# The head of chunk 0 computed inside the last projection group of an RWKV-7 block on eight cores

### Which function is being tuned?

```python
xn = _rmsnorm(x, g_mix_pre)
proj = jnp.einsum('btd,de->bte', xn, w_in)
mixed = (ps + (ps_prev - ps) * mu_shift).astype(f32)          # token shift; r | k | v | xw | xa | xg
log_w = -jax.nn.softplus(-(decay_bias + jnp.tanh(xw) @ w_decay_up)) - 0.5
decay = jnp.exp(-jnp.exp(log_w))
a = jax.nn.sigmoid(iclr_bias + xa @ w_iclr_up)
kk = heads(k * k_k)
kk = kk / jnp.maximum(jnp.sqrt(jnp.sum(kk * kk, axis=-1, keepdims=True)), 1e-12)
k = k * (1.0 + (a - 1.0) * k_a)
s_new, o = _wkv_recurrence(wkv_prev.astype(f32), rh, wh, kh, vh, kk, ah)   # delta rule over 2048 tokens
...                                                            # gates, pooling mixer, output projections, SwiGLU
```

### What was edited?

A class `First` owns the tiles of the head and its constants, partly over x tiles of phase A. Nine constants and `wiclr` are loaded in phase A, behind the tenth weight slab; the features of chunk 0 are loaded in the fifth job of the last group. The head's steps are spread over the last ten jobs of that group. In phase B, chunk 0 starts with the running sums of the decays and the exponentials. In phase C some tiles move to the same space. The other lines of the diff follow from renamed tiles and banks.

```diff
--- before.py
+++ after.py
@@ -114,13 +114,55 @@
 JOBS = [(s, g) for g in range(NG - 1) for s in STATE] + [(s, NG - 1) for s in SLABS]
 
 
-def phase_a(nc, io, dr, spent):
+XPART = KB * WIDTH
+NEARLY_IN = 10
+
+
+class First(Scope):
+
+
+    def __init__(self, nc, ctx):
+        super().__init__(nc, ctx, "f")
+        with ExitStack() as over:
+            rounded = lambda name, shape: over.enter_context(nc.sbuf_tensor(name, shape, F32R))
+            self.xh, self.xl = rounded("f_xh", [P, KB, WIDTH]), rounded("f_xl", [P, KB, WIDTH])
+        with ExitStack() as over:
+            over.enter_context(nc.sbuf_tensor("f_below", [P, NGB * TO], F32))
+            self.mT = rounded("f_mT", [P, KB, 2, TO])
+        self.space = self.sb("space", [P, 3 * XPART + 2900])
+        self.pD = self.ps("pD", [P, 2, 512])
+        self.used = 4 * RB * P + H * P
+        self.ld = self.take(DR)
+        self.sq = self.take(RB * P).rearrange("p (b t) -> p b t", b=RB)
+        self.fm = self.take(NSH * P).rearrange("p (s t) -> p s t", s=NSH)
+        self.pc, self.cnt0 = (self.take(2 * P).rearrange("p (b t) -> p b t", b=2) for _ in range(2))
+        self.kk, self.ka, self.bicl = (self.take(RB) for _ in range(3))
+        self.hka, self.cka, self.hbicl = (self.take(RB) for _ in range(3))
+        self.hsel, self.wdec, self.wiclr, self.trip = (self.take(n) for n in (2, DR, DR, P + 1))
+        self.mask = self.take(4 * P).bitcast(U32).rearrange("p (w t) -> p w t", w=4)
+        self.lvl = self.take(5 * P // 2).bitcast(F16).rearrange("p (l t) -> p l t", l=5)
+        self.w1 = self.take(P // 2).bitcast(F16)
+        self.ident, self.tw, self.mhalf = (self.take(n) for n in (P, P, H))
+        self.rn = self.take(2 * H).rearrange("p (i h) -> p i h", i=2)
+        self.first_in, self.f_in = self.sem("first_consts"), self.sem("f_in")
+        self.S = {x: self.sem(x) for x in "hbs mhs tws kq sq tw ss z tz ld ssc rn rb rt kn a tha f ic km".split()}
+
+    def take(self, n):
+        self.used += n
+        return self.space[:, self.used - n:self.used]
+
+    def work(self, i):
+        return self.space[:, i * RB * P:(i + 1) * RB * P].rearrange("p (b t) -> p b t", b=RB)
+
+
+def phase_a(nc, io, dr, spent, first):
     with ExitStack() as ctx:
         m = Scope(nc, ctx, "a")
         wraw = m.sb("wraw", [P, NWRAW, KB, P])
         wh, wl = m.sb("wh", [P, NST, KB, P], F32R), m.sb("wl", [P, NST, KB, P], F32R)
-        xraw = m.sb("xraw", [P, KB, WIDTH])
-        xh, xl = m.sb("xh", [P, 2, KB, WIDTH], F32R), m.sb("xl", [P, 2, KB, WIDTH], F32R)
+        xraw = first.space[:, 2 * XPART:3 * XPART].rearrange("p (k t) -> p k t", k=KB)
+        xh = first.xh, m.sb("xh", [P, KB, WIDTH], F32R)
+        xl = first.xl, m.sb("xl", [P, KB, WIDTH], F32R)
         rstd = m.sb("rstd", [P, NG, 3])
         mhalf = m.sb("mhalf", [P, 3])
         diag = m.sb("diag", [P, WIDTH])
...
@@ -202,8 +248,17 @@
                 sp.dma_start(dst[:], io[name]).then_inc(cons, 16)
             for i in range(2, 10):
                 load_w(i)
+            for dst, name in ((first.kk, "kk"), (first.ka, "ka"), (first.bicl, "bicl"), (first.hsel, "hsel"), (first.wdec, "wdec"),
+                              (first.trip, "trip"), (first.mask, "mask"), (first.lvl, "lvl"), (first.w1, "w1")):
+                sp.dma_start(dst, io[name]).then_inc(first.first_in, 16)
+            sp.dma_start(first.wiclr[64:P], io["wiclr"]).then_inc(first.first_in, 16)
             for j, (s, g) in enumerate(JOBS):
                 t0, n = GROUPS[g]
+                if j == job0(NG - 1) + 4:
+                    sp.wait_ge(ss_done, done(NG - 1))
+                    for b in range(2):
+                        sp.wait_ge(stored[b], landed(n_stored(NST - 2 + (NST - 2 + b) % 2) - 1))
+                    sp.dma_start(fm[:, STATE[0]:19], dr["fm"][:, STATE[0]:19, 0:P]).then_inc(first.f_in, 16)
                 if j == job0(g) + 1 and g + 1 < NG:
                     sp.wait_ge(ss_done, done(g))
                     for p in range(KB // 2):
...
@@ -255,6 +310,18 @@
                 power(g)
             for i in range(NST, NSLAB):
                 lo_w(pool, i, wl_pool_done)
+            pool.memset(first.mhalf, -0.5).then_inc(S["mhs"], 1)
+            pool.wait_ge(first.first_in, landed(NEARLY_IN - 1))
+            pool.wait_ge(first.f_in, landed(0))
+            pool.wait_ge(proj_done, done(used(0) - 1))
+            pool.tensor_tensor(kn, fm[:, RB:2 * RB], first.kk[:, :, None].broadcast_to([P, RB, P]), ALU.mult).then_inc(S["kq"], 1)
+            pool.wait_ge(S["kq"], done(0))
+            pool.tensor_tensor(sq, kn, kn, ALU.mult).then_inc(S["sq"], 1)
+            pool.wait_ge(S["ssc"], done(0))
+            pool.wait_ge(S["mhs"], done(0))
+            pool.tensor_tensor(rn[:, 1], rn[:, 0], first.mhalf, ALU.pow).then_inc(S["rn"], 1)
+            pool.wait_ge(S["f"], done(0))
+            pool.tensor_tensor(km, km, fm[:, RB:2 * RB], ALU.mult).then_inc(S["km"], 1)
 
         @block.scalar
         def _(act):
...
@@ -289,8 +356,40 @@
                 hi_x(g, range(KB))
                 squares(g)
                 keep_row(g)
+            def head_in():
+                act.wait_ge(first.first_in, landed(NEARLY_IN - 1))
+                act.activation(first.hbicl, first.bicl, ACT.Copy, scale=0.5).then_inc(S["hbs"], 1)
+                act.activation(first.hka, first.ka, ACT.Copy, scale=0.5).then_inc(S["hbs"], 1)
+                act.activation(first.cka, first.ka, ACT.Copy, scale=-0.5, bias=1.0).then_inc(S["hbs"], 1)
+                act.wait_ge(first.f_in, landed(0))
+                act.activation(tw[0:64], fm[0:64, 18], ACT.Tanh).then_inc(S["tw"], 1)
+
+            def head_decay():
+                act.wait_ge(proj_done, done(used(0) - 1))
+                act.wait_ge(S["z"], done(0))
+                act.activation(ld.rearrange("p (c k) -> p c k", c=2), pD[:, :, 0:384], ACT.Tanh, scale=0.5).then_inc(S["tz"], 1)
+
+            def head_rates():
+                act.wait_ge(S["a"], done(0))
+                act.wait_ge(S["hbs"], done(2))
+                for b in range(RB):
+                    ins = act.activation(ic[:, b], pD[:, b // 3, b % 3 * P:b % 3 * P + P], ACT.Tanh, scale=0.5, bias=first.hbicl[:, b:b + 1])
+                ins.then_inc(S["tha"], 1)
+                act.wait_ge(S["tha"], done(0))
+                for b in range(RB):
+                    ins = act.activation(km[:, b], ic[:, b], ACT.Identity, scale=first.hka[:, b:b + 1], bias=first.cka[:, b:b + 1])
+                ins.then_inc(S["f"], 1)
+                act.wait_ge(S["f"], done(0))
+                act.activation(ic, ic, ACT.Copy, scale=0.5, bias=0.5).then_inc(S["ic"], 1)
+
             for j in range(used(0), len(JOBS)):
                 s, i = JOBS[j][0], j - used(0)
+                if j == last_job - 9:
+                    head_in()
+                if j == last_job - 6:
+                    head_decay()
+                if j == last_job - 3:
+                    head_rates()
                 if i + NST < NSLAB:
                     hi_w(act, i + NST)
                 if s >= NFM:
...
@@ -363,6 +462,27 @@
                 dve.wait_ge(dif_done, done(n_mixed(j)))
                 dve.scalar_tensor_tensor(out[:, b, 0:w], dif[:, 0:w], mu[:, s:s + 1], raw[:, b, 1:1 + w], ALU.mult, ALU.add).then_inc(mixed_done, 1)
 
+            def decays():
+                dve.wait_ge(S["tz"], done(0))
+                dve.tensor_scalar(ld, ld, LOGW / 2, LOGW / 2, ALU.mult, ALU.add).then_inc(S["ld"], 1)
+                dve.tensor_scalar(rn[:, 0], pD[:, 0, 384:384 + H], 1e-24, None, ALU.max).then_inc(S["ssc"], 1)
+
+            def inverse_norms():
+                dve.wait_ge(S["rn"], done(0))
+                dve.tensor_copy(be.rearrange("p b t -> p (b t)").rearrange("p (h d) -> p h d", h=H),
+                                rn[:, 1, :, None].broadcast_to([P, H, HD])).then_inc(S["rb"], 1)
+
+            def unit_keys():
+                dve.wait_ge(S["rt"], done(0))
+                for c in range(2):
+                    pv = pD[:, c, 0:384].rearrange("p (b t) -> p b t", b=3)
+                    kv = kn[:, 3 * c:3 * c + 3]
+                    ins = dve.scalar_tensor_tensor(kv, kv, -1.0, pv, ALU.mult, ALU.mult)
+                ins.then_inc(S["kn"], 1)
+
+            dve.memset(tw[64:P], 0.0).then_inc(S["tws"], 1)
+            dve.wait_ge(S["tws"], done(0))
+            dve.memset(tw[64:65], 1.0).then_inc(S["tws"], 1)
             dve.wait_ge(gain_in, landed(0))
             for k in range(KB):
                 lo_x(0, k)
...
@@ -385,6 +505,12 @@
                     mean_square(g)
                     diagonal(g)
                 evacuate(j)
+                if j == last_job - 6:
+                    decays()
+                if j == last_job - 4:
+                    inverse_norms()
+                if j == last_job - 1:
+                    unit_keys()
                 if g + 1 < NG:
```

(122 more changed lines are left out.)

76 lines of the change are left out of this document (32 added, 44 removed).

### Where does the old version spend its time?

The page is one execution under the profiler, slowest core; times in us unless marked ns, Lnnn a source line. Parts: engine busy times, 40 slices in busy tenths (PEclk is TensorE's granted clock), DMA queues, the critical chain, the costliest instruction groups (busy, mean ns, idle before and its releaser), DMA issues. The chain is left out here.

```text
span 1565.9 us, 34157 instructions; the slowest of 8 cores (1544.3 to 1565.9 us)
## 1 busy us (share of the span) xinstructions
PE 1360.1 (87%) x14185; PEld 1226.3 (78%) x14185; DVE 1011.9 (65%) x1986; ACT 671.4 (43%) x1268; POOL 407.1 (26%) x313
## 2 busy tenths in 40 slices
PE   5989999999947888888888888888887879899996
PEld 5979999999936776777667777777675659799996
DVE  4655555689237877777777787777656337577742
ACT  4210110132235656556665565566435214454531
POOL 1100000066213334333433344333243420200001
PEclk8979999999968999999999999999988759899998
DMA  5621221245330000000000000010000037265650
GB/s 165 189 79 51 84 69 48 74 129 177 104 107 19 23 24 23 24 23 20 6 24 23 24 24 24 24 35 11 30 8 1 8 118 231 84 203 182 211 167 28
DMA packets 81591, 113.40 MB, mean 72 GB/s; under 512 B 13536, under 2 KB 65120, under 8 KB 81440
## 3 DMA queue, kind: packets, MB, share of 16 engines
q1 hardware_dynamic: 81440, 111.23, 22.9%
HBM read 92.60 MB, written 18.61 MB: 71 GB/s over the span
## 5 line engine op out<-in xcount | busy, mean ns | idle before, releaser
L63 PE MATMUL a_pp<-a_xh,a_wh 128*128 128x384 f32 (+2 forms) x824 | 267.1, 324 | 15.2 <-DVE a_wl L182 10.6
L64 PE MATMUL a_pp<-a_xl,a_wh 128*128 128x384 f32 (+2 forms) x824 | 265.1, 322 | 0.0
L65 PE MATMUL a_pp<-a_xh,a_wl 128*128 128x384 f32 (+2 forms) x824 | 265.0, 322 | 0.0
L992 DVE TENSOR_TENSOR b_x<-b_pB,b_lvl 128x512 f16<-128x512 f32 (+1 forms) x246 | 157.8, 673 | 59.1 <-PE b_pB L1358 58.4
L63 PEld LDWEIGHTS a_pp<-a_xh,a_wh 128*128 128x128 f32 x824 | 161.6, 196 | 17.2 <-issue 11.6
L64 PEld LDWEIGHTS a_pp<-a_xl,a_wh 128*128 128x128 f32 x824 | 161.4, 196 | 0.0
L65 PEld LDWEIGHTS a_pp<-a_xh,a_wl 128*128 128x128 f32 x824 | 161.3, 196 | 0.0
L1616 DVE TENSOR_TENSOR c_wl<-k_masked,c_wh 128x1024 fp32r<-128x1024 f32 (+1 forms) x76 | 99.3, 1308 | 42.4 <-ACT c_wh L1573 40.5
L1358 PE MATMUL b_pB<-b_t,b_ph 128*128 128x128 f16 (+1 forms) x984 | 95.3, 220 | 34.8 <-DVE b_x L992 11.5
L1573 ACT ACTIVATE c_wh<-k_masked 128x1024 fp32r<-128x1024 f32 (+1 forms) x76 | 85.5, 1128 | 82.1 <-PE c_pb L65 33.2
L1358 PEld LDWEIGHTS b_pB<-b_t,b_ph 128*128 128x128 f16 (+1 forms) x984 | 59.6, 97 | 65.9 <-ACT b_t L823 28.3
(11 more groups left out here) (293 smaller groups left out, 3712.5 us busy)
## 6 DMA issues: line engine op xcount, KB each, us to landing
k_masked<-in_w_ffn_in SPq DMA_DIRECT2D x44, 512.0 KB, 4.6
a_wraw<-in_w_in SPq DMA_DIRECT2D x38, 512.0 KB, 4.7
b_fm<-s_fm SPq DMA_DIRECT2D x14, 832.0 KB, 5.0
k_masked<-in_w_ffn_out SPq DMA_DIRECT2D x16, 704.0 KB, 4.2
s_fm<-a_out SPq DMA_DIRECT2D x52, 192.0 KB, 1.9
a_xraw<-in_xT SPq DMA_DIRECT2D x16, 384.0 KB, 5.9
s_fm<-a_out SPq DMA_DIRECT2D x33, 128.0 KB, 1.7
k_masked<-in_w_branch SPq DMA_DIRECT2D x8, 512.0 KB, 6.2
```

Of the source, the lines that this page charges most:

```text
L63: pe.matmul(out, lhs[0], rhs[0], start=first, stop=False)
L64: pe.matmul(out, lhs[0], rhs[1], start=False, stop=False)
L65: return pe.matmul(out, lhs[1], rhs[0], start=False, stop=last)
L992: dve.tensor_tensor(x16[0:n, hs, 0:n], bank(pB, g % 2, n), lb, ALU.mult).then_inc(S["xm"], 1)
```

### What were the times without the change?

| | |
|---|---|
| three runs | 1567.55, 1564.34, 1631.92 us |
| profiled execution | 1567.81 us; span of the slowest core (core 6) 1565.9 us, of all cores 1544.3 to 1565.9 us |
| busy on core 6 | PE 1360.1 us (87%), DVE 1011.9 (65%), ACT 671.4 (43%), POOL 407.1 (26%) |
| granted TensorE clock, mean | 0.931 on core 6, 0.943 on core 0 |
| clearing of `masked` (DVE) | 7.74 us, 440.97 to 448.71 us |
| first constant and last constant of phase B issued | 438.12 and 449.18 us |

### Faster or slower?

Run time stayed within half a per cent, down by 0.43%.

The changed kernel took 1558.01 us in the median of its runs (the first kernel 1574.29 us over as many, with a lowest of 1564.34 against 1555.28 us). The ratio of paired runs is 0.9957, with a 95% interval of 0.994 to 0.9973: about 6.7 us less, between 4 and 9 us. Three of the first kernel's seven runs and one of the changed kernel's seven fell in a slower state of the chip (1602 us and above), and the ratio compares the others, so the difference is read from it and not from the two medians. Forecast were 1553 us, about 15 us less.

The account below looks back on a forecast made before the run. A serial start-up, not engine throughput, was taken as the bound: phase B starts about 6.5 us later, but the product of rates and keys moves from 468.86 to about 454 us, 15 us gained, giving 1553 us (range 1545 to 1563).

Parts of the forecast that it names:

- What the move takes out of phase B: Start of phase B: product of rates and keys moves from 468.86 to about 454 us, behind VectorE's clear; 15 us gained.
- The two small fills that left: Start of phase B: their removal offsets part of the clear's 6.5 us shift; it ends at 453 to 455 us.
- The core used for the estimate: Slowest core, whose projections end at 433.7 us and whose first product of rates and keys starts at 468.86 us.
- What the head adds to a full TensorE: Last projection group: 5.5 us of products at full clock plus 1 us wait for GpSimd's squares, about 6.5 us.
- The constants near the start: Phase A near the start: constant loads, a few microseconds of issues, fall where weights are loaded well ahead.
- The way to the other side: Phase A: several microseconds' wait at each of three insertions, plus weights delayed by early constants; together 20 us, giving 1572 us.

### Why the forecast of faster was right and its 15 us were not

The main cause of the measured gain of about 6.7 us: the head of chunk 0 (its unit keys, decays and rates), with the landing of its constants, no longer stands serially at the start of phase B. That takes 19.25 us out of the stretch from the clear of the masked tile to chunk 0's first product of rates and keys (26.90 to 7.65 us in the mean of the cores). More than half of that was paid back in phase A: 10.0 us in the last projection group (115.40 to 125.37 us), and 1.2 us ahead of it. With the three suspected parts of the payment removed at once (the load of chunk 0's features late, the sums one job later, the head's constants later) the kernel took 1549.95 us, a ratio to the first kernel of 0.9894 against the change's 0.9957.

How much of the 19.25 us a smaller change would have brought stays open. In the first kernel the head's first step, on GpSimd, waited for the last constant until 6.5 us behind the start of the clear, and the product came 20.4 us after that step. Loading the constants early alone, with the head left in phase B, was not tried.

The time of 1558 us lies in the forecast range of 1545 to 1563 us, but the gain was less than half of the 15 us. In the means of the cores the span fell by 7.0 us. The 8 us that are missing are these: the last group grew by 10.0 us instead of 6.5 us (3.5 us), the start of phase B was cut by 18.9 us instead of 21.5 us (2.6 us), the last group started 1.2 us later, where no delay was forecast, and what lies behind the product took 0.8 us more, which was not followed.

**What the move takes out of phase B: right, slightly too large.** The forecast was that the first product would be freed from the head's chain and be held by VectorE's clear of 7.74 us, with the last group 6.5 us longer; that is a cut of 21.5 us from the last evacuation on. Measured in the mean: 34.2 to 15.3 us, a cut of 18.9 us. That the clear ends last is shown: with half of it given to GpSimd the product came 2.6 us earlier and then waited for the exponentials. The two small fills that left bought nothing, since the clear still starts behind 1.87 us without a wait that the profile shows, and starts 0.35 us later behind the last evacuation. The core used for the estimate also had the longest start of the eight (35.1 us).

**What the head adds to a full TensorE: the failed step.** It was priced at 5.5 us of products (the durations that it was taken from give 5.2 us) and 1 us of waiting, 6.5 us in all, and 10.0 us were measured. The products themselves were right, rather too dear: where nothing disturbs them, the sums and decays take 2.47 us, the rates 1.75 us and the transposes 0.71 us between two projections, 4.9 us together. The forecast also took VectorE and GpSimd for mostly idle in this group. The stretches of core 6 in the first kernel, the 20 mixed slabs first and then the rest of the group (columns: length, busy time of PE, PEld, DVE, ACT and POOL with their counts, granted clock, DMA share, GB/s), show that it holds of the rest alone:

```profile
318.40:392.60 74.20, 74.20 (x558) 74.20 (x558) 70.15 (x140) 23.33 (x23) 52.74 (x21) 1.00 0.54 163
392.60:433.70 41.10, 41.07 (x309) 40.83 (x307) 7.58 (x17) 10.77 (x20) 9.54 (x4) 1.00 0.31 99
```

VectorE is busy in 70.2 of the 74.2 us in which the load of the features falls. Missing from the sum were:

- *Waits for evacuations, 3.4 us in the mean, forecast as none.* TensorE writes its results to six banks, and VectorE empties them (the evacuation) and mixes 20 of the slabs into tiles that are then stored. The 832 KB load of chunk 0's features is issued in the fifth job of the group, in line with the stores and weights. VectorE then waits 3.6 to 7.9 us in sum for stores to land before it can mix (0 to 1.6 us before), needs 77.7 us instead of 73.0 us for its 20 mixed slabs, and TensorE runs out of its six banks. With the load moved behind the last weight slab these waits of TensorE vanished on all cores; with the load alone added to the first kernel they appeared (2.8 us). The forecast had no term for this load.
- *The wait for GpSimd's squares, 1.7 us in the mean instead of 1, and a lower clock behind it on five of the eight cores.* On one of them the granted clock was 0.50 from 404 to 408 us. Behind waits of 1.03 to 2.89 us the decay product took 1.75 to 2.91 us on those five cores; on the other three, behind waits of 0.92 to 1.67 us, it took 1.54 us, its time at the full clock. The projections behind it stood 0.23 us apart at the lower clock instead of 0.13. The forecast priced the decay product at the full clock and also allowed a wait right in front of it. With the sums one job later the first insertion (the distance between the projections in front of the sums and behind the decay product) fell from 4.92 us in the mean to 2.47 us.
- *Projections at half clock behind waits of both kinds, 2.4 us, forecast as none.* On each core 9 to 30 products came 0.15 to 0.4 us apart, most of them 0.23 us, and the second product behind the first insertion came up to 0.8 us after the one before it.
- *A gain that was not forecast either.* Once TensorE has waited, its projection products mostly come every 127.8 ns instead of 133.3 ns. By count some 500 of 862 products are faster for it, 2.8 us in the mean. In sum: 3.4 us of waits, 4.8 + 1.6 + 0.6 us for the three insertions and 2.4 us at half clock, less 2.8 us, is 10.0 us.

**The constants near the start: taken as free, and probably not free.** The forecast said that these issues fall where weights are loaded well ahead. On one core the ten issues push the first store and the x tiles of the next group back by 2.3 us. The first group is 69.4 to 70.6 us long in the four kernels that have them there and 67.8 to 69.1 us in the three that don't. How the delay passes on from there wasn't followed, and kernels with the same phase A differ by about 1.2 us there, so the size is open. The groups between were together 1.2 us shorter than before, so the last group starts 1.2 us later.

**The way to the other side.** It named waits at the three insertions and weights delayed by the early constants, together 20 us. Only the first insertion waits; the other two don't, and all the payments come to about 11 us at the end of phase A.

### What carries over to other kernels?

Work moved off a serial stretch into a "free" stretch of a full engine costs more than its own durations: price the wait in front of each inserted piece, the clock behind it, and above all the data it needs, since a transfer put in line with stores holds up whoever waits for those stores. Put such a load where the queue is idle and as late as its first reader allows, and insert a piece one job later than its input should be ready. Read the lag of the evacuating engine before assuming that a stage has room: here VectorE was already about four of its six banks behind TensorE in the kernel before (on core 3 it had read the 20th slab's bank at 381.1 us, and TensorE had been done with it since 369.6 us, at a pace of 3.2 us a slab).

### What did the runs show of the hardware that was not expected?

- TensorE's pace in a uniform stream has two values. In the kernel before, all eight cores ran 862 products of 280 columns at 133.3 ns each; after a wait, also one of 0.2 us or less, the same products mostly run at 127.8 ns, at a granted clock of 1.00 in both. In a few stretches they stayed at or went back to 133.3 ns, and on some cores the faster pace held from the third job on without such a wait. Why was not tried.
- On one core a wait of 1.03 us and twelve two-column products stood ahead of a granted clock of 0.50 over the next 4 us; on another a wait of 1.67 us at the same place was followed by the full clock. A wait of about 2 us for an evacuation was followed on several cores by some 14 products 0.23 us apart, and on others by none.
- VectorE's difference of two tiles takes 0.44 us or about 2 us, and its mixing step 0.51 or 2.46 us, on the same shapes; GpSimd's low halves of 2.4 us run beside it there. The timeline of VectorE on core 3 after the change has both kinds:

```profile
360.05 0.44 DVE L460 TENSOR_TENSOR a_dif<-a_raw 128x281 f32<-128x281 f32 x1
360.60 0.51 DVE L463 SCALAR_TENSOR_TENSOR a_out<-a_dif,a_mu,a_raw 128x281 f32<-128x281 f32 x1
...
361.76 2.38 DVE L460 TENSOR_TENSOR a_dif<-a_raw 128x281 f32<-128x281 f32 x1
...
365.95 2.46 DVE L463 SCALAR_TENSOR_TENSOR a_out<-a_dif,a_mu,a_raw 128x281 f32<-128x281 f32 x1
```

  Some 21 of the 40 such steps of the last group are long, before and after alike, so they don't explain the difference, but they are why VectorE has little to spare there. The Trainium skill, in "SBUF — State Buffer", section "SBUF: two separate sides", says that VectorE and GpSimd share a port pair that one of them holds for a whole instruction when VectorE's has two inputs in SBUF. Both of these steps have, and their long forms of about GpSimd's 2.4 us agree with that; no run here tested it.
